# Another home and a later load for the experts' raw bias, and a later place for its low part

## The edit

`b1_raw` gets the memory behind the ring's upper slots, in which the transposed tokens of the router (`h_t`) lie before and the experts' outputs (`y_sb`) later. Its load moves in SyncE's queue from ahead of the stores of `u` to behind them and behind the next ring load (`second_load(sp, 2)`), and it waits for the router's last logits. ScalarE makes the high part behind the router's exponential and gates instead of ahead of them. VectorE makes the low part behind the low part of the tokens and of chunk 3, and the wait for it ahead of `x_part` falls away; `select(0, 0)` also moves behind `x_part`.

```diff
-    b1_raw = at("b1_raw", [P, 2 * D], F32, B + 24576)
+    b1_raw = at("b1_raw", [P, 2 * D], F32, A + 24576)
...
             turned(2)
             turned(3)
-            act.wait_ge(b1_loaded, 64)
-            A_(b1_hl[:, 0:D], b1_raw[:, 0:D], ACT.Copy).then_inc(b1_hi_done, 1)
-            A_(b1_hl[:, D:], b1_raw[:, D:], ACT.Identity, bias=1.0).then_inc(b1_hi_done, 1)
             act.wait_ge(top_made, 1)
             A_(gexp[:, :], gexp[:, :], ACT.Exp).then_inc(top_exp, 1)
             act.wait_ge(gates_t_ps, 1)
             A_(gates_hl[:, :], bank[6][0:3 * E, :], ACT.Copy).then_inc(gates_hi_made, 1)
+            act.wait_ge(b1_loaded, 64)
+            A_(b1_hl[:, 0:D], b1_raw[:, 0:D], ACT.Copy).then_inc(b1_hi_done, 1)
+            A_(b1_hl[:, D:], b1_raw[:, D:], ACT.Identity, bias=1.0).then_inc(b1_hi_done, 1)
...
                 if first:
                     constants(2)
                     low_of(dve, EXPERT_SLOT[2], LEAD + 3, (LEAD + 2) % SPLITS)
-                    bias_low()
-                select(0, 0)
                 for j in range(EARLY * first, 4):
                     c = LEAD + j
                     if j == max(2, EARLY * first):
-                        if first:
-                            dve.wait_ge(b1_lo_done, 2)
                         x_part(base, 0, 0)
                         x_part(base, 0, 1, HT)
+                        select(0, 0)
                     low_of(dve, EXPERT_SLOT[j], base * PER_EXPERT + (c + 1), c % SPLITS)
+                if first:
+                    bias_low()
                 low(0, base)
...
             for m in range(EARLY - 1):
                 second_load(sp, m)
-            sp.wait_ge(chunk_used, N_IN + N_OUT)
-            for i in range(4):
-                sp.dma_start(b1_raw[E * i:E * i + E, :], b1[:, :]).then_inc(b1_loaded, 16)
             for t in range(TT):
                 sp.wait_ge(u_made, t + 1)
                 sp.dma_start(u_dram[t * P:(t + 1) * P, :], u2[t][:, :]).then_inc(u_stored[t // 2], 16)
             second_load(sp, EARLY - 1)
+            sp.wait_ge(logit_ps, TT)
+            for i in range(4):
+                sp.dma_start(b1_raw[E * i:E * i + E, :], b1[:, :]).then_inc(b1_loaded, 16)
             moe_sync(sp)
```

## What the kernel has to compute

```python
def moe_ffn(u, w_router, b_router, w1, b1, w2, b2):
    ...
    logits = (xt @ w_router + b_router).astype(jnp.float32)
    top_val, top_idx = lax.top_k(logits, TOP_K)
    gate = jax.nn.softmax(top_val, axis=-1)
    ...
    def expert_block(args):
        xb, e = args
        hid = clamped_swiglu(xb @ w1[e] + b1[e])
        return hid @ w2[e] + b2[e]
    ...
```

## The kernel as it stood

| what | value |
|---|---|
| median of 3 runs | 1482.64 us (1482.58 to 1485.44) |
| profiled execution, its own time | 1484.34 us |
| its span in the trace | 1482.4 us |
| busy share PE, DVE, ACT, POOL | 96%, 83%, 67%, 11% |
| PE's share of the chain that ended last | 91% |
| PE busy in the stretch 337 to 374 us | 37.00 of 37.00 us |
| mean of one ACT `w_hi` (L586), DVE `w_lo` (L595) | 1916 ns, 2289 ns |
| mean of one ACT `xe_hi` (L719) | 599 ns |

### One profiled run, no edit

One profiled execution on the slowest core, in us unless ns is written; L12 is line 12 of the kernel. 1 busy time (PEld: TensorE's weight loads), 2 busy tenths in 40 slices (PEclk: granted clock), 3 DMA queues, 4 the chain that ended last, 5 costly groups with the idle time before them and its releaser, 6 DMA issues.

```text
span 1482.4 us, 20758 instructions
## 1 busy us (share of the span) xinstructions
PE 1427.7 (96%) x6878; PEld 1178.9 (80%) x6878; DVE 1233.7 (83%) x1267; ACT 994.9 (67%) x935; POOL 157.7 (11%) x100
## 2 busy tenths in 40 slices
PE   6999898699999999999999999999999999999996
PEld 4778787578888888888888888888888888888884
DVE  5486354789999999999999999999999999999896
ACT  5445644177777777777777777777777777777773
POOL 0000120001111111111111111111111111111101
PEclk9999998599999999999999999999999999999998
DMA  7311304699999999999999999999999999999954
GB/s 303 112 57 58 128 29 175 202 377 377 371 376 378 372 373 367 372 378 374 371 369 377 368 376 371 375 374 373 371 374 374 370 377 367 376 373 373 372 202 144
DMA packets 73734, 467.28 MB, mean 315 GB/s; under 512 B 9173, under 2 KB 10750, under 8 KB 23006
## 3 DMA queue, kind: packets, MB, share of 16 engines
q1 hardware_dynamic: 64622, 433.75, 76.1%
q0 software_dynamic: 9072, 33.03, 8.4%
HBM read 443.67 MB, written 23.08 MB: 315 GB/s over the span
## 4 chain that ended last, share of the span: by engine, by line
PE 91%; DVE 3%; ACT 3%; issue 1%; DMA 1%; POOL 0%; SPq 0%; DVEq 0%; ACTq 0%; POOLq 0%
PE psum L1027 24%; PE psum L1028 23%; PE psum L1033 23%; PE psum L1042 2%; PE psum L1064 2%; PE psum L1802 2%; PE psum L1072 2%; PE psum L1804 2%; PE psum L1803 2%; PE psum L1053 2%; PE psum L1792 1%; PE psum L1794 1%; PE psum L1793 1%; PE psum L1915 1%; PE psum L1889 1%
## 5 line engine op out<-in xcount | busy, mean ns | idle before, releaser
L595 DVE TENSOR_TENSOR w_lo<-ring,w_hi 128x2048 fp32r<-128x2048 f32 x384 | 876.2, 2289 | 99.2 <-ACT w_hi L586 98.8
L586 ACT ACTIVATE w_hi<-ring 128x2048 fp32r<-128x2048 f32 x384 | 735.5, 1916 | 146.8 <-PE psum L1033 146.8
L1027 PE MATMUL psum<-w_hi,xe_hi 128*128 128x512 f32 x1024 | 410.7, 401 | 4.3 <-issue 4.3
L1028 PE MATMUL psum<-w_hi,xe_lo 128*128 128x512 f32 x1024 | 402.0, 393 | 0.0
L1033 PE MATMUL psum<-w_lo,xe_hi 128*128 128x512 f32 x1024 | 276.0, 392 | 0.2 <-DVE w_lo L595 0.2
L1027 PEld LDWEIGHTS psum<-w_hi,xe_hi 128*128 128x128 f32 x1024 | 193.1, 189 | 45.0 <-issue 5.1
L1033 PEld LDWEIGHTS psum<-w_lo,xe_hi 128*128 128x128 f32 x1024 | 192.7, 188 | 42.5 <-DVE w_lo L595 0.6
L1028 PEld LDWEIGHTS psum<-w_hi,xe_lo 128*128 128x128 f32 x1024 | 193.3, 189 | 39.2
L1027 PE MATMUL psum<-w_hi,hid_hi 128*128 128x512 f32 x512 | 205.9, 402 | 1.4 <-DVE hid_lo L863 1.4
L1028 PE MATMUL psum<-w_hi,hid_lo 128*128 128x512 f32 x512 | 200.1, 391 | 0.0
L662 POOL DMA_INDIRECT xe<-u_dram,slot_token x32 | 74.1, 2314 | 599.4 <-DVE slot_row L838 580.7
(11 more groups left out here) (267 smaller groups left out, 1375.4 us busy)
## 6 DMA issues: line engine op xcount, KB each, us to landing
ring<-stream SPq DMA_DIRECT2D x399, 1024.0 KB, 7.3
acc_dram<-h SPq DMA_DIRECT2D x5, 512.0 KB, 10.3
h<-x SPq DMA_DIRECT2D x1, 2048.0 KB, 7.6
u_dram<-u SPq DMA_DIRECT2D x4, 512.0 KB, 5.6
fin<-acc_dram SPq DMA_DIRECT2D x4, 512.0 KB, 6.6
y<-fin SPq DMA_DIRECT2D x4, 512.0 KB, 2.6
bias_flipped<-band_dram SPq DMA_DIRECT2D x1, 1024.0 KB
b_raw<-b SPq DMA_DIRECT2D x4, 256.0 KB, 7.2
```

The lines of the kernel that those rows point to most:

```text
L586: nc.scalar.activation(w_hi[parts][:, :], ring[ringslot][:, :], ACT.Copy).then_inc(hi_done, 1)
L595: nc.vector.tensor_tensor(w_lo[parts][:, :], ring[ringslot][:, :], w_hi[parts][:, :].bitcast(F32), ALU.subtract).then_inc(lo_done, 1)
L1027: MM(outs[n], xh[:, k0 + i, :], wh[:, i, cols], start=(first and i == 0), stop=False)
L1028: MM(outs[n], xl[:, k0 + i, :], wh[:, i, cols], start=False, stop=False)
```

## Measured

Run time went up by 0.83%.

The changed kernel takes 1495.38 us (median of 4, 1495.09 to 1495.91) against 1483.38 us for the kernel before (median of 4, the three above and one more, 1482.58 to 1485.44): ratio 1.0083, 95% interval [1.0069, 1.0097]. It is slower, by 12.0 us in the medians and 11.7 us in the two traces (spans 1494.1 and 1482.4 us).

What follows compares the result with a forecast made beforehand. TensorE was taken to bound the kernel from about 291 us; a start 9.9 us late plus 1.4 us ahead of the bias matmul gave +11.3 us, predicted 1494.2 us, range 1490.0 to 1499.0.

Steps and rivals of the forecast that it cites:

- TensorE bounds from there on, so a late start is a late end: From about 291 us TensorE bounds the kernel; moving the start of the experts' matmuls moves the end by as much.
- The load goes out at about 288.0 and is there at 297.6: In SyncE's queue: raw bias load issued behind the ring load at about 288.0 instead of 257.91, usable 9.6 us later.
- The fear that the transfers on its heels would delay it by a few us: On the load's way in: other transfers following right behind it may delay it by a few us.
- ScalarE's two copies and its split stand behind the load, and the first expert matmul comes 9.9 us late: On ScalarE: copies (1.06 us each) end at 299.7, then the token split; TensorE starts 9.9 us late.
- A gain of 2.5 us on VectorE, hidden by the late load: On VectorE: two bias instructions leave the path ahead of the tokens' low part, letting TensorE start about 2.5 us earlier.
- 1.4 us given back ahead of the bias matmul: On VectorE: two bias instructions (2.35 us) follow chunk 3's low part; bias matmul 11.7 us after start, not 10.23.
- 0.2 us from the router's exponential no longer waiting behind the copies: At the router: moving ScalarE's high part behind the exponential saves VectorE some 0.2 us.
- the second term: Ahead of the bias matmul: 1.4 us more, as VectorE's two bias instructions now follow chunk 3's low part.

## Afterwards

### Why the prediction was right, with one term too small

The main cause of the loss: the load of the raw bias was put in SyncE's queue behind a ring load that waits for the third chunk's low part (VectorE's subtraction on the experts' third weight chunk, at 285.4 us before and 285.6 after; some distances below count from its start), so that it goes out at 288.25 us instead of 257.91, and ScalarE stands and waits for it (23.5 us) with its split of the first tokens behind that wait. TensorE starts on the experts at 301.24 us instead of 290.99. With the load alone moved forward, to 265.58 us, the kernel took 1481.82 us instead of 1495.38 (the kernel before, beside it, 1483.87). With the load late and only ScalarE's copies moved behind the split, it took 1484.49. With the old home and VectorE's old order, and only the load and ScalarE's copies as late as in the changed kernel, it took 1494.73.

- **TensorE bounds from there on, so a late start is a late end: right.** The first matmul with the bias comes 12.26 us late in the trace, ScalarE's last rounding near the end 12.67 us late, and the span is 11.7 us longer. In between, TensorE is busy for 37.00 of 37.00 us in a stretch of either kernel, before from 337 to 374 us and after from 349 to 386.
- **The load goes out at about 288.0 and is there at 297.6: right.** It went out at 288.25 and ScalarE started on it at 297.93. The time until ScalarE could use it was taken from the same load at its old place, which had one ring load just ahead of it there too: 9.6 us before, 9.7 after. The fear that the transfers on its heels would delay it by a few us, which the range allowed for, was not borne out. The Trainium skill, "DMA: Bandwidth & Descriptors", section "Rules for kernel authors", advises to issue a DMA early and to wait on its semaphore late; the traces agree: with the load issued late and the wait for it early in ScalarE's list, it is 11.5 us more here from the third chunk's low part to the end.
- **ScalarE's two copies and its split stand behind the load, and the first expert matmul comes 9.9 us late: right, it was 10.25.** That a wait holds up all that follows it on an engine is seen in the 23.5 us up to 297.93 in which ScalarE does nothing, although the tokens lie ready for its split from 286.9 us on. The Trainium skill, "PSUM — Partial Sum Buffer", section "Engine vs sequencer instructions", says of ScalarE, VectorE and GpSimd that their queues are strict FIFO; the traces agree.
- **A gain of 2.5 us on VectorE, hidden by the late load: right.** With the load early the first expert matmul came 2.99 us after the start of the third chunk's low part, 5.62 before the change: 2.63 us gained.
- **1.4 us given back ahead of the bias matmul, since VectorE's two bias instructions now follow the low part of chunk 3: mechanism right, size too small.** The prediction put the bias matmul 11.7 us after the first expert matmul instead of 10.23; it was 12.24, so the term is 2.0 us and not 1.4. Two things share it. With TensorE's first stretch about as fast as before, the place on VectorE alone costs 1.3 us: with the load early the distance was 11.54 us, and 10.22, without a wait, once the two instructions stood in VectorE's gap ahead of chunk 3. TensorE's clock adds to that: in the changed kernel it stayed at half clock for almost 6 us after the first matmul instead of 4, so that ScalarE's high part of chunk 3, which the end of the first chunk releases, starts 5.56 us after the first matmul instead of 5.04. The prediction took the old 5.04 for granted. The slower stretch also covers part of VectorE's cost, so that of the 2.0 us TensorE waits 0.99 for VectorE and loses 1.0 by its own clock.
- **0.2 us from the router's exponential no longer waiting behind the copies: right, 0.29.** From VectorE's first instruction on the logits to its sum over the gates (`gates`, L500) it is 5.25 us instead of 5.54.
- **The new home: no cost seen.** The kernel with the old home and VectorE's old order, but the load late, needed 1208.5 us from the third chunk's low part to the end, and the changed one 1208.5 as well (before: 1197.0). No run changed the home alone. With the new home and the load early, the kernel was 2.0 us faster than before, so a cost of the home would have to be smaller than what the rest of the change gains.

The sum was 11.3 us, and the medians differ by 12.0. Added to the 1482.64 us of the kernel before it gives 1493.9; the forecast named 1494.2, and the measured 1495.38 us lies 1.2 us above that.

Part of the nearness in the traces is luck. The start and the second term were together 1.0 us too small (12.26 against 11.3), and the tail gave 1.0 us back: ScalarE's last rounding came 12.67 us late and the last square of the final norm 11.66. Between the two stand TensorE's last matmuls. Before, they began at half clock (granted 0.58 from 1466 to 1470 us, a matmul every 0.43 us up to 1469.3); in the changed kernel they ran at full clock (1.00 from 1478.8 to 1482 us). The change is not the reason, as the kernel with the early load showed half clock there and the three others full clock.

### What to carry to other kernels

A load moved in a queue moves to the slowest wait that stands ahead of it there: read when that wait is released before anything else, and then ask which instruction first waits for the load and what stands behind it in that engine's list. Here the place of the load alone decided between 12 us of loss and 2 us of gain, and with the load late the place of ScalarE's two copies decided between 12 us of loss and almost none (1484.49 us against 1483.87). Once a part is off the path, put it where its engine idles anyway: the same two bias instructions cost 1.3 us behind the low part of chunk 3 and nothing ahead of it.

### What the runs showed of the hardware

TensorE's granted clock at the start of the experts is not one fixed cost. Windows of the kernel before, then of the changed one (window: us, busy us and instructions of each engine, granted clock, DMA share, GB/s):

```profile
291.00:295.00 4.00, 4.00 (x10) 3.13 (x11) 0.48 (x1) 0.00 (x0) 0.00 (x0) 0.50 0.99 309
296.00:301.00 5.00, 5.00 (x24) 4.14 (x23) 2.59 (x2) 4.15 (x3) 0.00 (x0) 1.00 1.01 410
```

```profile
301.00:306.50 5.50, 5.26 (x12) 4.18 (x13) 0.88 (x3) 0.00 (x0) 0.00 (x0) 0.50 1.02 407
307.00:313.00 6.00, 5.49 (x24) 4.20 (x22) 4.22 (x3) 4.84 (x3) 0.00 (x0) 0.98 0.58 208
```

Both start at half clock (1.2 of 2.4 GHz, one matmul every 0.43 us), after an idle time of 4.1 us and of 14.3 us. The clock had been at 0.50 ahead of that idle time too, from 276 us on, with TensorE busy for 9.3 of 15 us up to 291 in both. The stretch at half clock ends at about 295 us, 4 us after the start, before, and at about 307, almost 6 us after it, in the changed kernel. The length of the idle time does not put these in order: the kernel with only the load late had 16.5 us of it and left half clock 3.5 us after its start, and the three kernels with 1.4 to 1.5 us of it left half clock about 4, 4 and 5 us after theirs.

In one trace the half clock came back after a short wait. In the kernel with the late load and the copies behind, TensorE waited 2.88 us ahead of its bias matmul at full clock, went on at full clock, and dropped soon after:

```profile
297.00:299.00 2.00, 1.90 (x8) 1.55 (x9) 1.97 (x2) 0.77 (x1) 0.00 (x0) 0.91 1.02 420
299.00:301.00 2.00, 2.00 (x6) 1.63 (x5) 0.37 (x1) 0.00 (x0) 0.00 (x0) 0.50 1.04 377
301.00:303.00 2.00, 2.00 (x8) 1.55 (x8) 0.77 (x2) 0.81 (x2) 0.00 (x0) 0.74 0.98 373
```

It ran at 0.50 from 299 to 301 us although it was busy for all of those 2.00 us. The eight matmuls from 298.59 to 301.95 us took 3.36 us, where eight at full clock take 1.8, so the drop cost about 1.5 us. That kernel had lost 0.7 us up to the bias matmul and 2.8 us up to ScalarE's last rounding, so the drop makes most of the 2.1 us between. With waits of 0.99 and 1.33 us at the same place (changed kernel, early load) nothing of the kind is seen in the starts of the matmuls.
